# Sixteen choices of experts beside the dense product, with every fourth lower weight half on GpSimd

**Profile.** One profiled execution on the slowest core, in us unless ns is written; L12 is line 12 of the kernel. 1 busy time (PEld: TensorE's weight loads), 2 busy tenths in 40 slices (PEclk: granted clock), 3 DMA queues, 4 the chain that ended last, 5 costly groups with the idle time before them and its releaser, 6 DMA issues.

```text
span 3529.0 us, 39039 instructions
## 1 busy us (share of the span) xinstructions
PE 2993.4 (85%) x14684; PEld 2298.7 (65%) x14684; DVE 2499.0 (71%) x3434; ACT 1155.1 (33%) x1751; POOL 605.3 (17%) x692
## 2 busy tenths in 40 slices
PE   6799997999989997999899999799999995444445
PEld 1488884546768885668799989688888883111122
DVE  7799875555766675546654544688989995877886
ACT  1311225323233234233553644344444441111101
POOL 1000000000000000000000000112222225666663
PEclk9899999999989998999899999899999997767777
DMA  9466671343756783437443433699999998999996
GB/s 409 162 250 238 257 273 42 119 179 143 282 207 255 286 314 123 185 117 307 144 156 144 168 144 144 245 410 409 407 413 408 417 396 317 366 352 365 375 379 264
DMA packets 149477, 932.67 MB, mean 264 GB/s; under 512 B 21552, under 2 KB 30000, under 8 KB 40880
## 3 DMA queue, kind: packets, MB, share of 16 engines
q0 software_dynamic: 77568, 520.24, 37.8%
q1 hardware_dynamic: 57616, 384.82, 27.6%
q10 hardware_dynamic: 14112, 25.17, 1.9%
HBM read 900.79 MB, written 29.36 MB: 264 GB/s over the span
## 4 chain that ended last, share of the span: by engine, by line
PE 53%; DVE 21%; DMA 8%; PEld 7%; issue 5%; ACT 3%; POOL 1%; another core or an unknown queue 1%; DVEq 0%; ACTq 0%; SPq 0%; PEldq 0%; POOLq 0%
PE psum L1004 21%; PE psum L951 16%; PEld psum L1004 7%; DVE psum L2102 7%; PE psum L1011 5%; DMA memr<-in_panels_dram 4%; DVE w_lo L1272 3%; PE psum L1150 3%; DVE junk L1685 2%; PE psum L1167 2%; DMA memh<-in_panels_dram 1%; PE psum L1158 1%; ACT w_hi L1266 1%; PE psum L1022 1%
## 5 line engine op out<-in xcount | busy, mean ns | idle before, releaser
L1272 DVE TENSOR_TENSOR w_lo<-memr,w_hi 128x1024 fp32r<-128x1024 f32 x614 | 737.3, 1221 | 402.0 <-ACT w_hi L1266 397.1
L1266 ACT ACTIVATE w_hi<-memr 128x1024 fp32r<-128x1024 f32 x614 | 640.9, 1056 | 940.9 <-DMA memr<-in_panels_dram 325.5
L1004 PE MATMUL psum<-h_hi,w_hi 128*128 128x512 f32 (+1 forms) x1664 | 590.7, 355 | 46.9 <-DVE w_lo L1272 32.2
L1004 PE MATMUL psum<-h_hi,w_lo 128*128 128x512 f32 (+1 forms) x1664 | 577.8, 347 | 0.0
L1004 PE MATMUL psum<-h_lo,w_hi 128*128 128x512 f32 (+1 forms) x1664 | 577.7, 347 | 0.0
L1685 DVE CUSTOM_DVE_ANT_0 junk<-memr 128x2048 bf16<-128x2048 f32 x224 | 512.2, 2286 | 74.9 <-DMA memr<-in_ada_dram 55.2
L1189 PE MATMUL psum<-memr,memh 128*128 128x512 f32 x480 | 250.2, 684 | 306.0 <-ACT memh L1623 172.7
L951 PE MATMUL psum<-w_hi,l_hi 128*128 128x512 f32 x1024 | 400.3, 391 | 15.4 <-DVE w_lo L1272 14.8
L951 PE MATMUL psum<-w_hi,l_lo 128*128 128x512 f32 x1024 | 399.5, 390 | 0.0
L951 PE MATMUL psum<-w_lo,l_hi 128*128 128x512 f32 x1024 | 399.4, 390 | 0.0
L1189 PEld LDWEIGHTS psum<-memr,memh 128*128 128x128 f32 x480 | 103.7, 221 | 452.1 <-issue 287.0
(11 more groups left out here) (243 smaller groups left out, 4324.9 us busy)
## 6 DMA issues: line engine op xcount, KB each, us to landing
memr<-in_panels_dram SPq DMA_DIRECT2D x323, 1024.0 KB, 7.0
memr<-in_ada_dram POOLq DMA_DIRECT2D x168, 1024.0 KB, 6.0
memh<-in_panels_dram SPq DMA_DIRECT2D x16, 1024.0 KB, 21.3
dots<-sq ACTq DMA_DIRECT2D x64, 256.0 KB
memh<-in_ada_dram POOLq DMA_DIRECT2D x8, 1024.0 KB, 15.7
memr<-in_xin_dram SPq DMA_DIRECT2D x1, 4096.0 KB, 40.6
gstore<-sq ACTq DMA_DIRECT2D x16, 256.0 KB
memh<-gstore SPq DMA_DIRECT2D x2, 2048.0 KB, 7.2
```

The source lines that it names most:

```text
L1004: ins = pe.matmul(bank(o["bank"])[:, 0:o["w"]], w_[:, c, :], x_[:, kc, :], start=kc == 0 and j == 0, stop=kc == DC - 1 and j == 2)
L1266: act.activation(w_hi[:, m % HALVES, :, :], slot[:, 8 * i:8 * i + 8, :], ACT.Copy).then_inc(hi_ready, 1)
L1272: dve.tensor_tensor(w_lo[:, m % HALVES, :, :], raw_panel(o["g"])[0][:, 8 * i:8 * i + 8, :], w_hi[:, m % HALVES, :, :].bitcast(F32), ALU.su ...
```

**Timings so far.**

| what | value |
|---|---|
| median of 3 runs | 3525.18 us |
| the profiled execution | 3530.63 us, its span 3529.0 us |
| PE busy | 2993.4 us (85%) |
| DVE busy | 2499.0 us (71%) |
| ACT busy | 1155.1 us (33%) |
| POOL busy | 605.3 us (17%) |
| mean rate from and to HBM | 264 GB/s |
| L1272, DVE, `w_lo`, 614 instructions | 737.3 us, mean 1221 ns |
| L2102, DVE, late row updates, 130 instructions | 306.2 us, mean 2356 ns |

**Task.**

```python
v1, i1 = lax.top_k(s1, 16)                      # s1, s2: 128 scores per token and head
v2, i2 = lax.top_k(s2, 16)
cand = (v1[..., :, None] + v2[..., None, :]).reshape(B, S, 8, 256)
vs, ic = lax.top_k(cand, 16)
e = take(i1, ic // 16) * 128 + take(i2, ic % 16)
w = softmax(vs)
ug = jnp.take(u, e, axis=0)                     # u, vt: 16384 rows of 2048 floats
act = gelu(einsum('thkd,td->thk', ug, h)) * w
vg = jnp.take(vt, e, axis=0)
y = einsum('thk,thkd->td', act, vg)
```

**Modification.** All sixteen choices are made in the dense stage, one unit in every eight steps. Every fourth half (counted from the first half of the dense product) is subtracted by GpSimd, which counts them on a semaphore of its own; `lo_wait` picks the semaphore that a half is on. The choice reads scores and tokens in place, without the two copies, uses a buffer of its own for what is left of each list, and in its last piece does like steps for both lists before it links to the next.

```diff
+        def by_pool(m):
+            return m >= first_dense and (m - first_dense) % 4 == 3
+
+        def lo_wait(eng, m):
+            if by_pool(m):
+                eng.wait_ge(lo_pool, (m - first_dense) // 4 + 1)
+            else:
+                eng.wait_ge(lo_ready, m + 1 - max(m - first_dense, 0) // 4)
...
+            def pool_half(o):
+                m = o["half"] + 1
+                if not by_pool(m):
+                    return
+                pool.wait_ge(hi_ready, m + 1)
+                pool.tensor_tensor(w_lo[:, m % HALVES, :, :], raw_panel(o["g"])[0][:, 8:16, :],
+                                   w_hi[:, m % HALVES, :, :].bitcast(F32), ALU.subtract).then_inc(lo_pool, 1)
+
+            pool_half(early_st["outs"][0])
+            pool_half(early_st["outs"][1])
             begin(pool, "pool", early_st)
             for n in range(EARLY):
                 pool.wait_ge(idx_ready, n + 1)
...
                     r = 2 * TOPK * n + j
+                    if r >= 3:
+                        pool_half(early_st["outs"][r - 1])
                     if r >= EARLY_SLOTS:
...
-                pe.wait_ge(lo_ready, m + 1)
+                lo_wait(pe, m)
...
             m = o["half"] + i
+            if by_pool(m):
+                return
             dve.wait_ge(hi_ready, m + 1)
...
-        LAST = EARLY_STEPS * (EARLY - 1)
         CHOICES = {0: (0, 2), 1: (0, 3)}
-        for n in range(EARLY - 1):
-            CHOICES.update({EARLY_STEPS * n + at: (n + 1, piece) for piece, at in enumerate((6, 11, 17, 23))})
-        CHOICES.update({LAST + at: (EARLY, piece) for piece, at in enumerate((2, 5, 8, 11))})
-        CHOICES.update({LAST + at: (EARLY + 1, piece) for piece, at in enumerate((14, 18, 22, 26))})
+        for n in range(1, 2 * HEADS):
+            CHOICES.update({8 * (n - 1) + at: (n, piece) for piece, at in enumerate((2, 4, 6, 8))})
...
-                if m + 2 < LATE:
-                    act_wexp(act, EARLY + m + 2)
...
-            if a == 0:
-                dve.tensor_copy(tok[:, :], one_unit(tokens, n))
-                link(dve.tensor_copy(s12[:, :, :].rearrange("p a b -> p (a b)"), one_unit(scores, n)))
-            link(top16(dve, link, s12[:, a, :], s12b[:, a, :], v16[:, a, :], i16[:, a, :]))
+            top16(dve, link, scores[:, n, P * a:P * a + P], choice["left"][:, a, :], choice["v16"][:, a, :], choice["i16"][:, a, :])
...
-                    if m + 2 < LATE and i in (2, 4):
-                        choose_keys(dve, EARLY + m + 2, i // 4, chain)
-                    if m + 2 < LATE and i == 6:
-                        choose_pairs(dve, EARLY + m + 2, chain)
-                    if m + 2 < LATE and i == 8:
-                        choose_experts(dve, EARLY + m + 2, chain)
```

More of the change, by code:

```diff
@@ L221, in build @@
         lo_ready = sem("lo_ready")
+        lo_pool = sem("lo_pool")
         half_used = sem("half_used")
@@ L603, in build @@
         st["ahead"], queries["then"] = 4, st
+        early_half = st["outs"][0]
         g += N_EXP // P
@@ L627, in build @@
         early = [gr for st in stages if st["kind"] == "norm" for gr in st["groups"] if gr.get("early")]
+        first_dense = early_half["half"]
+        def by_pool(m):
[5 more added lines that the diff above has]
+                eng.wait_ge(lo_ready, m + 1 - max(m - first_dense, 0) // 4)
         def ended(e, k):
@@ L676, in build, with raw_panel @@
         ROPE_TURNS = (7, 9, 11, 13)
+        def raw_panel(g):
+            if g < first_u:
+                return raw_at(g, TILES, P), w_in_s[slot_of[g]], 16 * (use_of[g] + 1)
+            n, s_ = divmod(g - first_u, DENSE_SLOTS)
+            return region(dense_at[s_], TILES, P), u_in[s_], 16 * (n + 1)
         block = ctx.enter_context(nc.Block())
@@ L741, in _ @@
                             if nxt - DENSE_SLOTS >= first_u:
-                                sp.wait_ge(lo_ready, split_of[nxt - DENSE_SLOTS]["half"] + 2)
+                                for i in range(2):
+                                    lo_wait(sp, split_of[nxt - DENSE_SLOTS]["half"] + i)
                             load_u(nxt)
@@ L785, in small, with choice_buffers @@
             return v if dt is F32 else v.bitcast(dt)
[L787 to L798, removed]
+        def choice_buffers(small):
+            return dict(left=small(2, P), v16=small(2, TOPK), i16=small(2, TOPK, dt=U32), i16f=small(2, TOPK),
+                        cand=small(S), candb=small(2, S), vs=small(TOPK), ic=small(TOPK, dt=U32), ab=small(2, TOPK, dt=U32),
+                        abf=small(2, TOPK), e16=small(2, TOPK), nvs=small(4), vexp=small(TOPK))
+        choice = choice_buffers(small)
         wgt = small(2 * HEADS, TOPK)
-        nvs = small(4)
-        tok = small(1)
         act16 = small(2, TOPK)
@@ L804, in build @@
         coef = small(TOPK)
-        vexp = small(TOPK)
         assert small_at[0] <= AR + 6144
@@ L857, in row @@
                 ).then_inc(row_in[r % NSLOT], 16)
+            pool_half(early_st["outs"][2 * TOPK * EARLY - 1])
             u_outs = early_st["outs"]
@@ L863, in _ @@
             for j in range(DENSE_SLOTS):
-                pool.wait_ge(lo_ready, u_outs[-DENSE_SLOTS + j]["half"] + 2)
+                for i in range(2):
+                    lo_wait(pool, u_outs[-DENSE_SLOTS + j]["half"] + i)
                 pool.sem_inc(held, 1)
@@ L895, in build @@
         one_t = sb("one_t", [P, 1])
[L897 to L900, removed]
         def pe_gemm(pe, st):
@@ L1230, in build @@
         fm = sb("fm", [P, S])
[L1232 to L1237, removed]
         def paced(st, part, taken):
@@ L1556, in act_wexp @@
             act.wait_ge(vs_ready, n + 1)
-            act.activation(vexp[:, :], vs[:, :], ACT.Exp, bias=nvs[:, 0:1], accum_out=nvs[:, 1:2]).then_inc(wexp_ready, 1)
-        LAST = EARLY_STEPS * (EARLY - 1)
+            b = choice
+            act.activation(b["vexp"], b["vs"], ACT.Exp, bias=b["nvs"][:, 0:1], accum_out=b["nvs"][:, 1:2]).then_inc(wexp_ready, 1)
         CHOICES = {0: (0, 2), 1: (0, 3)}
-        for n in range(EARLY - 1):
-            CHOICES.update({EARLY_STEPS * n + at: (n + 1, piece) for piece, at in enumerate((6, 11, 17, 23))})
-        CHOICES.update({LAST + at: (EARLY, piece) for piece, at in enumerate((2, 5, 8, 11))})
-        CHOICES.update({LAST + at: (EARLY + 1, piece) for piece, at in enumerate((14, 18, 22, 26))})
+        for n in range(1, 2 * HEADS):
+            CHOICES.update({8 * (n - 1) + at: (n, piece) for piece, at in enumerate((2, 4, 6, 8))})
         def act_early(act, k_):
@@ L2025, in dve_mixed, with top16 @@
             dve_normed2(dve, 1)
-        def top16(dve, link, s, sb_, v, ix):
+        def top16(dve, link, s, left, v, ix):
             dve.sem_inc(held_dve, 1)
@@ L2032, in top16 @@
             dve.max_index(ix[:, 0:8], v[:, 0:8], s)
-            link(dve.match_replace(sb_, v[:, 0:8], s, -3e38))
+            link(dve.match_replace(left, v[:, 0:8], s, -3e38))
             dve.sem_inc(held_dve, 1)
-            link(dve.max(v[:, 8:16], sb_))
+            link(dve.max(v[:, 8:16], left))
             dve.sem_inc(held_dve, 1)
-            return dve.max_index(ix[:, 8:16], v[:, 8:16], sb_)
+            link(dve.max_index(ix[:, 8:16], v[:, 8:16], left))
         def choose_keys(dve, n, a, link):
-            if a == 0:
-                dve.tensor_copy(tok[:, :], one_unit(tokens, n))
-                link(dve.tensor_copy(s12[:, :, :].rearrange("p a b -> p (a b)"), one_unit(scores, n)))
@@ L2052, in choose_pairs @@
-            link(top16(dve, link, cand[:, :], candb[:, :], vs[:, :], ic[:, :]))
-            dve.tensor_scalar(nvs[:, 0:1], vs[:, 0:1], -1.0, None, ALU.mult).then_inc(vs_ready, 1)
-        def choose_experts(dve, n, link):
[L2057 to L2069, removed]
@@ new lines, in choose_pairs @@
+            b = choice
+            dve.tensor_copy(b["i16f"], b["i16"])
+            link(dve.tensor_tensor(b["cand"].rearrange("p (a b) -> p a b", a=TOPK),
+                                   b["v16"][:, 0, :].unsqueeze(2).broadcast_to([P, TOPK, TOPK]),
+                                   b["v16"][:, 1, :].unsqueeze(1).broadcast_to([P, TOPK, TOPK]), ALU.add))
+            top16(dve, link, b["cand"], b["candb"][:, 0, :], b["vs"], b["ic"])
+            dve.tensor_scalar(b["nvs"][:, 0:1], b["vs"][:, 0:1], -1.0, None, ALU.mult).then_inc(vs_ready, 1)
@@ new lines, in choose_experts @@
+        def choose_experts(dve, n, link):
+            b = choice
+            eqs = [b["candb"][:, a, :].rearrange("p (k j) -> p k j", k=TOPK) for a in range(2)]
+            dve.tensor_scalar(b["ab"][:, 0, :], b["ic"], 4, None, ALU.logical_shift_right)
+            link(dve.tensor_scalar(b["ab"][:, 1, :], b["ic"], 15, None, ALU.bitwise_and))
+            link(dve.tensor_copy(b["abf"], b["ab"]))
+            for a in range(2):
+                ins = dve.tensor_tensor(eqs[a], b["abf"][:, a, :].unsqueeze(2).broadcast_to([P, TOPK, TOPK]),
```

(17 more changed lines are left out.)

**Predicted.** The prediction took TensorE to bind the dense stage, DVE close behind, and DMA the late stage once choices left. 130 - 48 = 82 us lost, less 25 us late, made 57 us slower, rounded up to 3590 us; range 3500 to 3650 us.

**Effect.** Slower: a run takes 3.4% more time than it did.

The changed kernel is slower: 3645.13 us (median of 8 runs, 3640.19 to 3647.97) against 3526.14 us for the kernel before (median of 8 runs). The ratio is 1.0337, with a 95% interval of 1.0326 to 1.0348, some 119 us. The profiled execution has a span of 3643.2 us.

What follows compares the result with a forecast made beforehand.

Steps and rivals of the forecast that it cites:

- What binds the dense stage: Dense stage: TensorE binds, PE busy 100.00 of 100 us, with DVE close behind at 92.55.
- The choices: Dense stage: ten choices moved in add 130 us to DVE, 82 us beyond its 48 us of slack.
- GpSimd beside DVE: Dense stage: each GpSimd subtraction holds DVE off as long as DVE would have needed, cancelling the 78 us taken off.
- The late stage: Late stage: with ten choices gone the DMA binds; about 6% of some 490 us, 25 us, is won.
- The sum: Whole kernel: 82 us more in the dense stage less 25 us late, 57 us slower, rounded up to 3590 us.
- The way to a faster kernel: Dense and late stages: GpSimd and DVE independent, about 4 us lost, 25 us regained, 3504 us; chance of faster 0.28.

**Why the prediction was right, and where its sizes were off.**

The main cause of the slowdown: in the dense stage GpSimd's subtraction and DVE's instructions with two inputs in SBUF take turns, so that each holds the other off. Handing 64 subtractions to GpSimd took 64 x 1.22 = 78 us of work off DVE and stretched DVE's other instructions by 134 us; with ten choices added to the same engine in the same stage, DVE fell behind TensorE. The dense stage grew from 714.8 to 838.3 us and the kernel from 3526.14 to 3645.13 us. When a needless GpSimd subtraction was added to the kernel before, with DVE's work left as it was, the time rose to 3613.19 us; when GpSimd filled a buffer with zeros in the same place, the time stayed at 3532.99 us.

- **What binds the dense stage.** The prediction said TensorE, with DVE close behind it. That held: in a window of 100 us of that stage PE was busy all the time before, and 86.16 us after, when DVE had become the limit.
- **The choices.** The prediction put 130 us more on DVE, 82 beyond a slack of 48 us if nothing was taken off. With the choices moved alone the dense stage grew by 60.0 us. The mechanism was right, the size 22 us too large, and both of its terms were: the ten choices added 86 us to DVE's busy time, not 130, and 26 us of its idle time could be used, not 48. The slack had been read as the idle time before two groups of instructions; in all DVE was idle for 78 us of that stage.
- **GpSimd beside DVE.** The prediction read a shared way into SBUF from GpSimd's gathers, which took 1127 and 1160 ns beside DVE's dense work and 958 ns late, and let each GpSimd subtraction hold DVE off for 1.22 us, so that relief and hindrance cancel. The clue was sound: in the timeline of the kernel before, 111 early gathers began during one of DVE's subtractions, and 110 of them ended 0.8 us after it, while the 16 that began with DVE idle took 0.94 to 0.98 us. So they waited out DVE's instruction, most of which was over when they began, and the means hid it. The mechanism was right; this is the term that was mis-sized. Each one held DVE off for about 2.1 us, and on top of the moved choices the handover cost 63.5 us (838.3 against 774.8 us of dense stage) instead of nothing. That GpSimd might need longer than DVE for the same subtraction was said, but the sum went without it: it measured 2851 ns in the mean, 2.37 to 2.41 us where it did not wait.
- **The late stage.** The prediction expected the DMA engines to bind once DVE was free, and 25 us back (its own 6% of 490 us would be 29). DVE did become free (53 to 60 instead of 80 of 100 us busy), but the stage gave back only 7.7 us. GpSimd sends out one gather every 1.25 us, two for each row, which is no faster than the DMA engines can move the rows, so time lost in a pause is not won back. With half of the gathers from `dots` left out the stage took 524.7 us instead of 577.4 and the rows moved at 415 GB/s instead of 366 to 381; that run left out the small transfers too, so this cause is in part argued.
- **The sum.** 82 + 0 - 25 = 57 us had been rounded up to some 65, 3590 us; measured by the profiles it was 60.0 + 63.5 - 7.7 = 115.8 us (less 1.6 us ahead of the dense product), near the upper end of the range of 3500 to 3650 us. The choices were priced too high, the handover to GpSimd too low, and the late gain too high.
- **The way to a faster kernel** that the prediction named was a DVE and a GpSimd that do not hinder each other, 3504 us. Handing over the subtractions alone, without moving choices, gave 3559.86 us, slower than before by a ratio of 1.0089: the handover brought no gain there either. It cost 26.9 us of dense stage then, and 63.5 us once the moved choices had used up DVE's spare time.

On this point the Trainium skill, SBUF — State Buffer, section "Who interferes with whom", says that a DVE instruction with two SBUF inputs contends with a GpSimd instruction that reads SBUF, not with one that only writes it; its section "SBUF: two separate sides" says that the one that starts first has the ports that the two engines share for its whole instruction, while the other is blocked. The runs agree in each part: the row update of 4.49 us instead of 2.35 beside a subtraction, and DVE's means of 1220, 2349 and 2288 ns beside a fill. The Trainium skill, GPSIMD Engine Reference, section 3.1, gives a `tensor_tensor` add of 2048 floats as 1.96 times slower on GpSimd than on DVE; the 2.4 us against 1.22 us of the undisturbed subtractions here agree.

**What to carry to other kernels.**

Work handed from DVE to GpSimd was no relief here, where it reads SBUF and DVE's own work reads two operands from SBUF: look first at what DVE runs in that stage, and price the handover as nearly GpSimd's whole undisturbed duration on DVE (2.1 of 2.4 us here), less what it takes off. To see whether two instructions hinder each other, look at those that overlap in the timeline; a mean over all of them can hide it, or say nothing. Before work is moved from a stage where an engine looks like the limit, find which limit comes next there; here it was, as far as the runs show, the rate at which gathers are issued, so that 97 us less work for DVE in the late stage (334.1 instead of 431.1 us busy) brought back 7.7 us. And a stage in which one engine is always busy takes added work on a second engine only up to a part of that engine's idle time, here 26 of 78 us.

**What the runs showed of the hardware that was not expected.**

- GpSimd's fill of 128x2048 floats took 1817 ns and did not lengthen DVE's long instructions with two inputs (1220, 2349 and 2288 ns), where its subtraction of half as many elements, 128x1024, cost DVE about 2.1 us each time in the mean. But it held off each CAST and TENSOR_SCALAR of 128x16 that began within it until its end (a CAST up to 0.83 us instead of 0.17).
- The hindrance goes both ways: GpSimd's subtraction took 2.37 to 2.41 us where DVE ran no instruction with two inputs as it began, and up to 4.43 us where one had 2.16 us left.
- A MAX8 that began within one of GpSimd's subtractions took its usual 0.28 to 0.30 us, a small TENSOR_TENSOR with two inputs 2.51 us instead of 0.42.
- In the late stage indirect gathers leave GpSimd at a steady 1.25 us each, 0.94 us busy and 0.30 us between, whether they fetch 1 MB of rows or 128 single values. In the dense stage, where DVE ran a subtraction as most of them began, they took longer, 1.13 and 1.16 us in the mean.
